# A two-layer encoder trunk on eight cores: the start of the schedule rewritten as one function per engine, with a second gate buffer

**Trace summary.** How to read it: one execution, slowest core, us unless ns; L and a number is a source line. 1 busy time by engine, 2 the same in 40 slices (tenths; PEclk the granted TensorE clock), 3 DMA queues, 4 the chain that set the end, 5 groups by cost and what they waited for, 6 DMA issues and landing times.

```text
span 651.0 us, 14239 instructions; the slowest of 8 cores (645.4 to 651.0 us)
## 1 busy us (share of the span) xinstructions
PE 599.0 (92%) x4829; PEld 419.1 (64%) x4829; DVE 430.9 (66%) x769; ACT 402.1 (62%) x762; POOL 129.7 (20%) x162
## 2 busy tenths in 40 slices
PE   0179789999989999999999999999999999999996
PEld 0067466576756767676767776767676767767662
DVE  0286164867748575858597876768685859494866
ACT  2126667557737566766677675857575758585661
POOL 6025000402222120202021413020202020212110
PEclk9999889999989999999999999999999999999999
DMA  8999998694689255322233978432314131301002
GB/s 146 207 204 170 203 196 162 134 193 69 128 164 190 69 140 120 130 66 97 83 115 82 210 156 144 146 109 42 121 39 111 49 96 68 96 36 50 22 14 98
DMA packets 45443, 76.06 MB, mean 117 GB/s; under 512 B 30516, under 2 KB 30644, under 8 KB 43452
## 3 DMA queue, kind: packets, MB, share of 16 engines
q0 software_dynamic: 6624, 31.98, 28.5%
q1 hardware_dynamic: 38748, 43.16, 22.8%
HBM read 79.07 MB, written 17.83 MB: 149 GB/s over the span
## 4 chain that ended last, share of the span: by engine, by line
PE 82%; DMA 10%; ACT 2%; DVE 2%; issue 2%; POOL 1%; SPq 0%; DVEq 0%; ACTq 0%; POOLq 0%
PE ps L416 34%; PE ps L496 16%; PE ps L427 9%; PE ps L463 7%; DMA sb_WA<-w_q 6%; PE ps L479 6%; PE ps L402 2%; PE ps L385 2%; DMA sb_WB<-ada 2%; PE ps L440 2%; PE ps L448 1%; PE ps L436 1%; DMA x<-sb_xres 1%; DMA sb_xres<-xin 1%; PE ps L371 1%
## 5 line engine op out<-in xcount | busy, mean ns | idle before, releaser
L416 PE MATMUL ps<-sb_hT,sb_WA 128*128 128x256 bf16 x1920 | 221.0, 273 | 0.3 <-DMA sb_WA<-w_q 0.3
L416 PEld LDWEIGHTS ps<-sb_hT,sb_WA 128*128 128x128 bf16 x1920 | 186.9, 98 | 25.1 <-issue 0.8
L844 ACT ACTIVATE sb_PT<-ps 128x512 bf16<-128x512 f32 x204 | 114.9, 588 | 21.2 <-PE ps L463 20.6
L1487 POOL COPY sb_Kz<-sb_Kn 64x1536 bf16<-64x1536 bf16 (+1 forms) x40 | 55.9, 1398 | 216.4 <-DVE sb_Kn L1102 213.8
L1499 POOL TENSOR_TENSOR sb_rden<-sb_rden,sb_sg 128x512 f32<-128x512 f32 x34 | 39.2, 1154 | 211.2 <-ACT sb_rden L853 211.0
L463 PE MATMUL ps<-sb_Qz,sb_Kz 128*128 128x256 bf16 x408 | 70.1, 275 | 4.5 <-ACT sb_PT L844 4.0
L496 PE MATMUL ps<-sb_Wout,sb_yTa 128*128 128x512 bf16 x272 | 69.8, 379 | 2.2 <-DVE sb_yTa L1178 1.5
L496 PE MATMUL ps<-sb_Wout,sb_yTm 128*128 128x512 bf16 x272 | 69.8, 379 | 0.0
L427 PE MATMUL ps<-sb_WA,sb_hT 128*128 128x512 bf16 x272 | 66.7, 390 | 0.0
L1127 DVE TENSOR_REDUCE sb_ssv<-sb_vsq 128x8 f32<-128x512 bf16 x34 | 23.3, 686 | 57.4 <-ACT sb_vsq L813 56.9
L1190 DVE TENSOR_TENSOR ps<-ps,sb_gate_bc 128x512 f32<-128x512 f32 x68 | 47.2, 694 | 20.1 <-PE ps L496 20.0
(11 more groups left out here) (114 smaller groups left out, 739.2 us busy)
## 6 DMA issues: line engine op xcount, KB each, us to landing
x<-sb_xres SPq DMA_DIRECT2D x18, 512.0 KB, 3.4
sb_xres<-x SPq DMA_DIRECT2D x17, 512.0 KB, 4.0
out<-sb_xres SPq DMA_DIRECT2D x16, 512.0 KB, 2.7
sb_WB<-ada POOLq DMA_DIRECT2D x12, 512.0 KB, 11.3
sb_xres<-xin SPq DMA_DIRECT2D x12, 512.0 KB, 5.6
sb_Wout<-w_out POOLq DMA_DIRECT2D x4, 1024.0 KB, 37.9
sb_xres<-xin POOLq DMA_DIRECT2D x6, 512.0 KB, 58.3
sb_Wout<-ada POOLq DMA_DIRECT2D x4, 512.0 KB, 24.3
```

The costliest lines, as they stand in the source:

```text
L416: m = nc.tensor.matmul(pj[:, jj * 256:(jj + 1) * 256], lhsT=W[:, kc, c0:c0 + 128], rhs=H[:, kc, :], start=(kc == 0), stop=(kc == 7))
L844: nc.scalar.activation(out=PT[kv * 3 + r][:], in_=ps[3 + t % 2][:], func=AF.Exp).then_inc(s_pt, 1)
L1487: nc.gpsimd.tensor_copy(out=Kz[kv][half, :, c:c + n.w], in_=bass.AP(tensor=v.tensor, offset=v.offset, ap=[list(v.ap[0]), [0, 6], list(v.ap ...
```

**Starting point.**

| | us |
|---|---|
| median of three runs | 652.02 |
| lowest and highest | 650.68, 652.04 |
| the profiled execution (its span; cores 645.4 to 651.0) | 651.0 |

**Task.**

```python
cond = jax.nn.silu(c)
for l in range(DEPTH):
    ada = cond @ w_ada[l] + b_ada[l]
    shift, scale, gate = jnp.split(ada, 3, axis=-1)
    h = _rms(x) * norm_gain[l]
    h = h * (1.0 + scale[:, None, :]) + shift[:, None, :]
    proj = h @ w_in[l]
    q, k, v, g_attn, u, v_gm, g_gm = jnp.split(proj, splits, axis=-1)
    attn = _windowed_gqa(q, k, v, q_gain[l], k_gain[l], sink[l])   # softmax over 3 blocks, ALiBi, sink
    gm = _chunked_gmlp(u, v_gm, w_s[l], b_s[l])                    # u * (W_s RMS(v_gm) + b_s)
    y = jnp.concatenate([attn * jax.nn.silu(g_attn), gm * jax.nn.silu(g_gm)], axis=-1)
    x = x + gate[:, None, :] * (y @ w_out[l])
```

**Patch.** On every engine the end of the prologue, `first` and `second` become one function `opening`, with the same statements of the same sizes in another order and on other banks. The output of SiLU for the gMLP gate, `sgg`, gets two buffers, and so `gate_gmlp` of a pair waits for the `gated_u` of the pair two before, not of the one before. The order of the DMA requests for weights is as before. The bodies of `first` and `second` and the old prologue statements go; they stand in the listing above and are left out here; of the new functions every line is shown. The engines follow in this order: TensorE, ScalarE, VectorE, GpSimd, SyncE.

```diff
...
-    sgg = sb("sgg", [128, 4, 256], BF16)
+    sgg = [sb(f"sgg{i}", [128, 4, 256], BF16) for i in range(2)]
...
+        def opening():
+            p0, p1, p2 = pairs[0:3]
+            n0, n1, n2, n3, n4 = units[0:5]
+            k_proj(n0, 7)
+            v_proj(n0, 1)
+            k_norm(n0, 7)
+            k_proj(n1, 0)
+            k_norm(n1, 0)
+            v_proj(n1, 7)
+            turn(n2, 0, 1)
+            project(p0, "q", 0, 2, s_q, s_qn)
+            turn(n2, 1, 1)
+            q_norm(p0, 0, 7)
+            project(p0, "q", 1, 4, s_q, s_qn)
+            project(p1, "q", 0, 5, s_q, s_qn)
+            q_norm(p0, 1, 7)
+            k_proj(n2, 1)
+            project(p1, "q", 1, 6, s_q, s_qn)
+            v_proj(n2, 2)
+            q_norm(p1, 0, 0)
+            k_norm(n2, 1)
+            project(p0, "ga", 0, 0, s_ga, s_sg)
+            score(p0, 0, 0, 0)
+            score(p0, 0, 0, 1)
+            q_norm(p1, 1, 7)
+            score(p0, 0, 0, 2)
+            project(p0, "gg", 0, 2, s_gg, s_sgg)
+            score(p0, 0, 1, 0)
+            project(p0, "ga", 1, 7, s_ga, s_sg)
+            score(p0, 0, 1, 1)
+            weigh(p0, 0, 0)
+            score(p0, 0, 1, 2)
+            project(p0, "gg", 1, 0, s_gg, s_sgg)
+            vgm(p0, 0, 7)
+            score(p0, 1, 0, 0)
+            weigh(p0, 0, 1)
+            score(p0, 1, 0, 1)
+            vgm(p0, 1, 0)
+            score(p0, 1, 0, 2)
+            project(p0, "u", 0, 2, s_u, s_ug)
+            score(p0, 1, 1, 0)
+            gmlp(p0, 0, 1)
+            project(p0, "u", 1, 7, s_u, s_ug)
+            score(p0, 1, 1, 1)
+            weigh(p0, 1, 0)
+            score(p0, 1, 1, 2)
+            score(p1, 0, 0, 0)
+            gmlp(p0, 1, 2)
+            score(p1, 0, 0, 1)
+            turn(n3, 0, 7)
+            weigh(p0, 1, 1)
+            project(p1, "u", 0, 1, s_u, s_ug)
+            score(p1, 0, 0, 2)
+            project(p1, "ga", 0, 2, s_ga, s_sg)
+            project(p1, "ga", 1, 0, s_ga, s_sg)
+            turn(n3, 1, 7)
+            project(p1, "gg", 0, 2, s_gg, s_sgg)
+            gate0(0, 0)
+            project(p1, "gg", 1, 7, s_gg, s_sgg)
+            score(p1, 0, 1, 0)
+            score(p1, 0, 1, 1)
+            project(p1, "u", 1, 2, s_u, s_ug)
+            vgm(p1, 0, 0)
+            k_proj(n3, 1)
+            gate0(1, 2)
+            score(p1, 0, 1, 2)
+            score(p1, 1, 0, 0)
+            weigh(p1, 0, 0)
+            out(p0, 0, 0, 2)
+            v_proj(n3, 7)
+            project(p2, "q", 0, 0, s_q, s_qn)
+            k_norm(n3, 1)
+            score(p1, 1, 0, 1)
+            weigh(p1, 0, 1)
+            out(p0, 0, 1, 7)
+            q_norm(p2, 0, 1)
+            out(p0, 1, 0, 2)
+            out(p0, 1, 1, 7)
+            gmlp(p1, 0, 1)
+            score(p1, 1, 0, 2)
+            score(p1, 1, 1, 0)
+            vgm(p1, 1, 2)
+            project(p2, "q", 1, 0, s_q, s_qn)
+            score(p1, 1, 1, 1)
+            out(p1, 0, 0, 7)
+            weigh(p1, 1, 0)
+            q_norm(p2, 1, 2)
+            score(p1, 1, 1, 2)
+            out(p1, 0, 1, 1)
+            gmlp(p1, 1, 2)
+            weigh(p1, 1, 1)
...
+        opening()
...
-            ac.wait_ge(s_ug, 2 * p.g)
-            nc.scalar.activation(out=sgg[:, 2 * jp:2 * jp + 2, :], in_=ps[bk].rearrange("p (a b) -> p a b", a=2),
+            if p.g >= 2:
+                ac.wait_ge(s_ug, 2 * (p.g - 1))
+            nc.scalar.activation(out=sgg[p.g % 2][:, 2 * jp:2 * jp + 2, :], in_=ps[bk].rearrange("p (a b) -> p a b", a=2),
...
+        def opening():
+            p0, p1, p2 = pairs[0:3]
+            n0, n1, n2, n3, n4 = units[0:5]
+            square(2)
+            k_square(n0, 7)
+            scale(2)
+            k_square(n1, 0)
+            k_scale(n0, 7)
+            k_scale(n1, 0)
+            q_square(p0, 0, 2)
+            q_scale(p0, 0, 7)
+            q_square(p0, 1, 4)
+            q_square(p1, 0, 5)
+            q_scale(p0, 1, 7)
+            k_square(n2, 1)
+            q_scale(p1, 0, 0)
+            k_scale(n2, 1)
+            q_square(p1, 1, 6)
+            prob(p0, 0, 0, 0)
+            prob(p0, 0, 0, 1)
+            q_scale(p1, 1, 7)
+            prob(p0, 0, 0, 2)
+            prob(p0, 0, 1, 0)
+            gate_attn(p0, 0, 0)
+            gate_gmlp(p0, 0, 2)
+            gate_attn(p0, 1, 7)
+            gate_gmlp(p0, 1, 0)
+            prob(p0, 0, 1, 1)
+            prob(p0, 0, 1, 2)
+            v_square(p0, 0, 7)
+            prob(p0, 1, 0, 0)
+            v_scale(p0, 0)
+            prob(p0, 1, 0, 1)
+            v_square(p0, 1, 0)
+            prob(p0, 1, 0, 2)
+            invert(p0, 0)
+            v_scale(p0, 1)
+            prob(p0, 1, 1, 0)
             square(3)
             scale(3)
...
+            prob(p0, 1, 1, 1)
+            prob(p0, 1, 1, 2)
+            prob(p1, 0, 0, 0)
+            prob(p1, 0, 0, 1)
+            prob(p1, 0, 0, 2)
+            gate_attn(p1, 0, 2)
+            gate_attn(p1, 1, 0)
+            gate_gmlp(p1, 0, 2)
+            invert(p0, 1)
+            gate_gmlp(p1, 1, 7)
+            square(4)
+            prob(p1, 0, 1, 0)
+            prob(p1, 0, 1, 1)
+            v_square(p1, 0, 0)
+            k_square(n3, 1)
+            prob(p1, 0, 1, 2)
+            scale(4)
+            prob(p1, 1, 0, 0)
+            v_scale(p1, 0)
+            prob(p1, 1, 0, 1)
+            k_scale(n3, 1)
+            q_square(p2, 0, 0)
+            invert(p1, 0)
+            q_scale(p2, 0, 1)
+            prob(p1, 1, 0, 2)
+            prob(p1, 1, 1, 0)
+            v_square(p1, 1, 2)
+            q_square(p2, 1, 0)
+            v_scale(p1, 1)
+            q_scale(p2, 1, 2)
+            prob(p1, 1, 1, 1)
+            prob(p1, 1, 1, 2)
...
+        opening()
...
-                                    in1=sgg[:, 2 * jp:2 * jp + 2, :], op=ALU.mult).then_inc(s_ug, 1)
+                                    in1=sgg[p.g % 2][:, 2 * jp:2 * jp + 2, :], op=ALU.mult).then_inc(s_ug, 1)
...
+        def opening():
+            p0, p1, p2 = pairs[0:3]
+            n0, n1, n2, n3, n4 = units[0:5]
+            modulate(n0, 0, 1)
+            modulate(n0, 1, 2)
+            modulate(n1, 0, 7)
+            modulate(n1, 1, 3)
+            k_place(n0, 7)
+            normed(2)
+            v_place(n0, 1)
+            modulate(n2, 0, 1)
+            v_place(n1, 7)
+            modulate(n2, 1, 1)
+            k_place(n1, 0)
+            q_place(p0, 0, 2)
+            v_place(n2, 2)
+            q_place(p0, 1, 4)
+            k_place(n2, 1)
+            q_place(p1, 0, 5)
+            q_place(p1, 1, 6)
+            denominator(p0, 0, 0)
+            v_reduce(p0, 0)
+            denominator(p0, 0, 1)
+            v_reduce(p0, 1)
+            v_norm(p0, 0, 7)
+            gated_u(p0, 0, 2)
+            v_norm(p0, 1, 0)
+            attend(p0, 0)
+            gated_u(p0, 1, 7)
             normed(3)
...
+            denominator(p0, 1, 0)
+            mixed(p0, 0, 1)
+            modulate(n3, 0, 7)
+            mixed(p0, 1, 2)
+            modulate(n3, 1, 7)
+            denominator(p0, 1, 1)
+            gate0(0, 0)
+            attend(p0, 1)
+            gated_u(p1, 0, 1)
+            gated_u(p1, 1, 2)
+            gate0(1, 2)
+            v_reduce(p1, 0)
+            v_norm(p1, 0, 0)
+            normed(4)
+            denominator(p1, 0, 0)
+            v_place(n3, 7)
+            out(p0, 0, 0, 2)
+            k_place(n3, 1)
+            denominator(p1, 0, 1)
+            out(p0, 0, 1, 7)
+            out(p0, 1, 0, 2)
+            q_place(p2, 0, 0)
+            out(p0, 1, 1, 7)
+            attend(p1, 0)
+            mixed(p1, 0, 1)
+            v_reduce(p1, 1)
+            modulate(n4, 0, 1)
+            v_norm(p1, 1, 2)
+            out(p1, 0, 0, 7)
+            q_place(p2, 1, 0)
+            denominator(p1, 1, 0)
+            out(p1, 0, 1, 1)
+            denominator(p1, 1, 1)
+            mixed(p1, 1, 2)
+            modulate(n4, 1, 1)
...
+        opening()
...
-            if g == 1:
-                po.wait_ge(s_g0, 2)
...
-            if 1 <= g <= 3:
+            if g in (2, 3):
...
+
+        def opening():
+            p0, p1 = pairs[0:2]
+            n0, n1, n2, n3 = units[0:4]
+            po.wait_ge(d_cols, 16)
+            ones(n0)
+            copy_k(n0, 0)
+            copy_k(n0, 1)
+            ones(n1)
+            copy_k(n1, 0)
+            copy_k(n1, 1)
+            ones(n2)
+            copy_k(n2, 0)
+            copy_k(n2, 1)
+            weight(p0, 0)
+            ones(n3)
+            weight(p0, 1)
+            copy_k(n3, 0)
+            copy_k(n3, 1)
+            weight(p1, 0)
+            po.wait_ge(s_g0, 2)
+            load_ada1(0)
+            load_ada1(1)
+            load_ada1(2)
+            load_ada1(3)
...
-        po.wait_ge(d_cols, 16)
...
+        opening()
+        for g in range(2, NPAIR):
...
+
+        def opening():
+            p0, p1 = pairs[0:2]
+            turn(units[4])
+            store(p0, 0)
+            store(p0, 1)
```

(57 more changed lines are left out.)

**Effect.** The kernel needs nearly the same time, 0.25% less.

The changed kernel took 650.39 us in the median against 652.10 us for the kernel before, 1.7 us less; the ratio is 0.9975 (95% interval 0.9964 to 0.9986). Measured again on another chip it took 651.48 us against 654.15 us, a ratio of 0.9957 (0.9940 to 0.9973). A few executions of either kernel took 679 us and more; they are left out of the ratios.

A forecast was written before the change was run, and what follows sets the result against it. The opening was taken as bound by TensorE's own order, then by DMA weight arrival. Waits of 6.7 us plus 1.1 us of clock, 7.8 us at best, less about 3 gave 5 us: 647.0 us, range 643.5 to 651.0.

The forecast's parts named there:

- the waits in them: Opening, TensorE: four waits for PSUM banks that ScalarE or VectorE hasn't drained, 6.7 us in all.
- the clock beside them: TensorE, 70 to 80 us: granted clock 0.83 costs 17% of 6.71 busy us, about 1.1 us, some recovered.
- the landing of the weights: Opening, DMA order untouched: u lands near 77 us, gate matrices near 92 us, output weights later still.
- The two long waits: Opening, TensorE: stops of 3.29 and 2.07 us; the change removes 4 to 5 us of 5.4.
- the two short ones: Opening, TensorE: waits of 0.73 and 0.60 us for undrained PSUM banks.
- best case of 7.8 us: Opening: 6.7 us of waits plus 1.1 us of clock, the gain at best.
- new waits for weights: Opening, TensorE: new waits eat part of the gain; about 3 us taken off 7.8 leaves 5 us.
- u could come 3 us earlier: Opening: u weights land near 77 us, TensorE asked at 80 us before; the rest is gained behind u.
- the opening's gain is carried to the end: From 200 us TensorE does not idle, 399.74 us busy of 400, so the opening's gain or loss stays.

**Why the prediction was wrong.**

The change was forecast at 5 us faster and brought 1.7 us, 2.7 us on another chip.

**What limited the gain.** The end of the prologue was reordered too and lost 5.2 us ahead of TensorE's first score (62.1 to 67.3 us in the median of the cores), while the steps behind it gained 6.1 us (60.6 to 54.6 us from the first score to the last vg product of p1). What is left there is 0.9 us, read from one execution of each kernel; the rest of the measured 1.7 us was not traced to a place. The forecast weighed only the steps: its sum holds the waits in them, the clock beside them and the landing of the weights. The end of the prologue, which the change reorders on every engine, has no term in it. Putting that at nothing, without a reason, is the step that failed; it measured 5.2 us. In the changed kernel TensorE starts its first q product at 52.9 us on core 3, 3.3 us after the q weights landed; in the kernel before it waited for these weights.

**How the prologue lost it.** Statements of an engine are done in order. On VectorE the placing of n0's keys was put ahead of the norm of n2. Those keys wait for ScalarE's factors, which come at 49.16 us; the norm's own factors were there at 46.15 us. VectorE idled for 4.04 us and the norm began at 49.62 us instead of 46.04 us; the turning of n2 and q of p0 and p1 follow on TensorE. The Trainium skill, page "PSUM — Partial Sum Buffer", section "Engine vs sequencer instructions", says that the queues of ScalarE, VectorE and GpSimd are strictly first in, first out; the 4.04 us of idling ahead of a norm that could run agree. With only the values of n0 and the norm put back ahead of the keys the kernel took 649.13 us, a ratio of 0.9918 to the kernel before, where the change has 0.9957 to 0.9975, and the first score came 2.6 us earlier. Moving the keys to other banks let their projection begin at 41.8 us instead of 43.8 us on core 1, but the norm began at 49.16 us instead of 49.17 us, and no gain is shown; with the norm put first, the banks added nothing either (0.9914 and 0.9918). So of the 5.2 us the order on VectorE is 2.6 us, shown. The other 2.6 us were not taken apart. One suspect is ScalarE, which now squares n1's keys before it makes the factors of n0's and waits 1.97 us in between; that order was not put back by itself.

**The clock.** The forecast put the granted clock of 0.83 from 70 to 80 us at some 1.1 us, to come back in part. It did come back: 1.00 on core 3 from 60 to 640 us. The term was too small: between the first score and the last vg product TensorE was busy for some 2 us less on nearly the same products, and the kernel before had 0.92 from 80 to 90 us too. But in the prologue the clock fell. On core 3 it is 0.83 from 50 to 60 us, behind waits of 0.68, 0.93 and 1.21 us, and the 16 matmuls of the first q product took 2.96 us there and up to 3.62 us on others; with the norm first they took 1.91 us on every core. That fits the two levels, 1.2 and 2.4 GHz: 3.62 is 1.9 times 1.91. On two of the slow cores the clock's rows read 1.00 from 50 to 60 us all the same, so the clock is argued there from the doubled times alone. The Trainium skill, page "TensorE: Matmul & The Clock Gate", section "What's actually happening", puts it so that the throttled state is the default and activity releases it; the trace agrees, with a slow first product behind idling and full speed in the ones that follow. Longer idling in sum does not explain it: from 38 us to the first score TensorE waited for 9.8 us in the changed kernel and for 9.2 us with the norm first (medians). With the norm first the wait of 1.21 us straight ahead of the turning of n2 is gone; that this wait is what cost the clock is not shown.

**The waits in the steps.** The two long waits were to lose 4 to 5 of their 5.4 us. On core 3 they went from 3.29 and 2.07 us to 1.02 and 1.02 us, 3.3 us less; with the two short ones 6.7 us became 2.6, 4.1 us less. The mechanism was right and this term somewhat too large. ScalarE loads a table ahead of the four gates and another behind them, 1.28 us each, and the second falls into the wait of 3.29 us. Both loads are still there in the changed kernel, with projections on TensorE meanwhile. The forecast's sum then took its best case of 7.8 us for waits and clock, not what it expected of them; 6.1 us were measured.

**The weights.** The forecast took off some 3 us for new waits for weights, a size that it worked out from no row; its rows gave that u could come 3 us earlier. In the changed kernel no core waits for u, for the gate matrices or for the output weights behind its first score, so this step was wrong as an account of the change: the prologue had already made TensorE late. The bound itself is real: with the old prologue and the new steps together, TensorE waited for these weights for 1.6 to 3.9 us a core, 2.5 us in the median. Its first score came 3.9 us earlier, its last vg product only 1.6 us, and that kernel took 650.24 us, a ratio of 0.9932 to the kernel before. The forecast's total would have fitted that kernel, 654.55 - 650.24 = 4.3 us against 5, though not by its terms.

**What stands behind the opening.** That the opening's gain is carried to the end was read from TensorE on core 3 between 200 and 600 us. Between 122 and 200 us, and on some cores later, there are losses that differ from core to core: TensorE waits up to 2.39 us for the second layer's adaLN weights near 180 us on two to four cores of every profile. In the profiles of the two kernels the stretch from the last vg product of p1 to the end took 524.1 to 530.0 us, and in the median of the cores it was the same within 0.2 us before and after. So the gain is carried on most cores, but the slowest core, which is the time, holds losses larger than the change.

**What else was ruled out.** That the new prologue is harmless, or itself the gain: alone, with the old steps, it made the kernel 7.1 us slower (a ratio of 1.0112), of which 2.95 us is a wait that the new steps fill with other work. What the second gate buffer is worth by itself was not tried.

**What to carry to other kernels.**

Price every stretch that a reordering touches, not only the one with the visible waits: where engines do their statements in order, go through each engine's list for a statement that waits late and now stands ahead of one that is ready early and feeds the path. A gap in front of a DMA arrival is only slack as long as the work still gets there first, and taking out one loss is worth no more than the distance to the next bound, here the landing of the weights.

**What the runs showed of the hardware that was not expected.**

The norm of n2 on VectorE is two instructions of the same shape. In the changed kernel GpSimd began to copy keys during the first (at 49.91 us on core 3); the first took 0.74 us, the second 1.32 us, both together 1.98 us. Where VectorE did the norm ahead of the keys and GpSimd copied none meanwhile, they took 0.74 and 0.75 us, 1.41 us together; the kernel before has 1.42 us. That the copies are the cause was not tested by itself.
